# Moving the evictions of a recurrence chain one place in the order of ScalarE and VectorE

### What is the reference?

```python
for l in range(DEPTH):                                   # DEPTH = 2, SEQ = 512, D_MODEL = 2048
    u = x @ w_in[l]
    (cb, cc, ch, cg, cq, ckv, kpe, mg, rcols, rg) = _split(u, IN_SIZES)
    y_conv = _short_conv_branch(cb, cc, ch, cg, conv_w[l])
    y_mla  = _mla_branch(cq, ckv, kpe, mg, ...)
    y_rwkv = _rwkv7_branch(rcols, rg, ...)               # 8 heads of 64: the recurrence below
    mix = jnp.concatenate([y_conv, y_mla, y_rwkv], axis=-1)
    x = _layer_norm(DEEPNORM_ALPHA * x + mix @ w_out[l], ln_g[l], ln_b[l])

def step(state, inp):                                    # over 512 positions
    r_t, w_t, k_t, v_t, a_t, b_t = inp
    sa = jnp.einsum('bhvk,bhk->bhv', state, a_t)
    state = state * w_t[:, :, None, :] + sa[..., None] * b_t[:, :, None, :] + v_t[..., None] * k_t[:, :, None, :]
    return state, jnp.einsum('bhvk,bhk->bhv', state, r_t)
```

### What does the change do?

On both engines the same number of `weave` calls stays, but most of those in the recurrence move from ahead of an eviction to behind it. On VectorE the eviction of LT goes ahead of the first step, the second step goes from the middle of the mask products to behind the first X, and in and behind the levels one step less stands ahead of each eviction of XT, X, AV, A and G. On ScalarE one step less stands ahead of each eviction of Z, W and of what follows; U keeps its place. At the meeting ScalarE copies the first four tiles of `mix_hi` (the convolution's) before it meets the other engines, not after.

```diff
             V.wait_ge(GR.after("masks", l))
+            V.tt(LT, bank("LT"), bc(strictT, m3, 1), MUL).then_inc(*VR.step("LT", *u))
             weave(V)
-            V.tt(LT, bank("LT"), bc(strictT, m3, 1), MUL).then_inc(*VR.step("LT", *u))
             V.tt(Lm, bank("L"), bc(strict, m3, 1), MUL).then_inc(*VR.step("L", *u))
...
-            weave(V)
             V.tt(RK, bank("RK", C), bc(inclT, [P, HC, C], 1), MUL).then_inc(*VR.step("RK", *u))
...
             V.tt(X, X, bc(ident, m3, 1), ADD).then_inc(*VR.step("X", *u, 1))
+            weave(V)
             for m in LEVELS:
-                weave(V, 2)
+                weave(V)
                 V.wait_ge(PR.after("XT", *u, m))
...
                 V.tt(XT, XT, side.of("XT", *u, m).rearrange("p (a b) -> p a b", b=P), ADD).then_inc(*VR.step("XT", *u, m))
+                weave(V)
                 if m < 32:
-                    weave(V)
...
                     V.tt(X, X, side.of("X", *u, m).rearrange("p (a b) -> p a b", b=P), ADD).then_inc(*VR.step("X", *u, m))
-            weave(V, 2)
+                    weave(V)
+            weave(V)
             V.cp(AV, bank("AV")).then_inc(*VR.step("AV", *u))
...
             V.tt(GT, bank("G", C), rch[:, half * HC:half * HC + HC, :], ADD).then_inc(*VR.step("G", *u))
+            weave(V)
...
             for m in LEVELS:
-                weave(E)
                 E.act(ZT, bank("Z", m), ACT.Copy).then_inc(*SR.step("Z", *u, m))
-                weave(E, 2 if m < 32 else 1)
-            weave(E)
+                weave(E, 3 if m < 32 else 2)
             E.act(Wt, bank("W"), ACT.Copy).then_inc(*SR.step("W", *u))
             weave(E, 2)
             E.act(U_rw, bank("U"), ACT.Copy).then_inc(*SR.step("U", *u))
...
-            weave(E, 2)
+            weave(E, 3)
...
+            for k in range(GRAIN):
+                E.wait_ge(VR.after("conv", l, k))
+                E.act(mhi[:, k, :], mix[:, k, :], ACT.Copy).then_inc(*SR.step("mix_high", l, k))
             SR.note("all", "mla", l)
             meet(E, "mla", l)
...
             for k in range(KT):
-                E.act(mhi[:, k, :], mix[:, k, :], ACT.Copy).then_inc(*SR.step("mix_high", l, k))
+                if k >= GRAIN:
+                    E.act(mhi[:, k, :], mix[:, k, :], ACT.Copy).then_inc(*SR.step("mix_high", l, k))
```

### What did one profiled run look like?

The page is one execution under the profiler, slowest core; times in us unless marked ns, Lnnn a source line. Parts: engine busy times, 40 slices in busy tenths (PEclk is TensorE's granted clock), DMA queues, the critical chain, the costliest instruction groups (busy, mean ns, idle before and its releaser), DMA issues.

```text
span 3862.7 us, 45334 instructions
## 1 busy us (share of the span) xinstructions
PE 3750.9 (97%) x18532; PEld 2993.8 (78%) x18532; DVE 1888.5 (49%) x3373; ACT 1364.8 (35%) x2514; POOL 350.2 (9%) x363
## 2 busy tenths in 40 slices
PE   8999999999998999999999998999999999999999
PEld 6888878666786888878766786877888777787887
DVE  5453554333556453544333667556944445544432
ACT  4232332333325332332333433332243444443322
POOL 2211112000121211112000240000000000000000
PEclk9999999999999999999999999999999999999999
DMA  4111111111222111111111223533333332234433
GB/s 149 55 55 55 55 45 65 66 60 49 77 93 74 55 55 55 55 55 55 66 57 53 73 91 115 142 108 115 114 120 119 138 104 104 88 128 144 138 134 115
DMA packets 89743, 337.50 MB, mean 87 GB/s; under 512 B 25664, under 2 KB 26048, under 8 KB 57920
## 3 DMA queue, kind: packets, MB, share of 16 engines
q1 hardware_dynamic: 89536, 334.61, 25.9%
HBM read 303.12 MB, written 31.46 MB: 87 GB/s over the span
## 4 chain that ended last, share of the span: by engine, by line
PE 87%; DVE 9%; ACT 3%; issue 1%; DMA 1%; SPq 0%; ACTq 0%; DVEq 0%
PE bank L151 85%; DVE weights_lo L159 2%; PE bank L154 2%; DVE BP L159 1%; DVE Z L159 1%; DVE mix L159 1%; ACT weights_hi L192 1%; DMA ld_bc<-in_bc 0%; ACT L192 0%; DVE xlo L159 0%; DVE diff L159 0%; ACT wide_tmp L192 0%; ACT carried L192 0%; DVE tmp_p L159 0%; DVE carried L159 0%
## 5 line engine op out<-in xcount | busy, mean ns | idle before, releaser
L151 PE MATMUL bank<-xhi,weights_hi 128*128 128x512 f32 x3072 | 1281.2, 417 | 42.3 <-DVE xlo L159 21.2
L159 DVE TENSOR_TENSOR weights_lo<-weights,weights_hi 128x512 fp32r<-128x512 f32 x976 | 694.6, 715 | 1128.5 <-ACT weights_hi L192 1124.3
L151 PE MATMUL bank<-xhi,weights_lo 128*128 128x512 f32 x3072 | 1206.7, 393 | 0.0
L151 PE MATMUL bank<-xlo,weights_hi 128*128 128x512 f32 x3072 | 1203.3, 392 | 0.0
L192 ACT ACTIVATE weights_hi<-weights 128x512 fp32r<-128x512 f32 x976 | 609.8, 627 | 1053.2 <-PE bank L151 1049.9
L151 PEld LDWEIGHTS bank<-xhi,weights_hi 128*128 128x128 f32 x3072 | 583.1, 190 | 172.9 <-issue 48.6
L151 PEld LDWEIGHTS bank<-xhi,weights_lo 128*128 128x128 f32 x3072 | 579.3, 189 | 128.3
L151 PEld LDWEIGHTS bank<-xlo,weights_hi 128*128 128x128 f32 x3072 | 582.8, 190 | 102.0 <-issue 6.3
L151 PEld LDWEIGHTS bank<-mix 128*128 128x128 f32 x1792 | 232.7, 191 | 40.6 <-ACT mix L192 14.5
L151 PE MATMUL bank<-mix 128*128 128x128 f32 x1792 | 237.5, 275 | 14.9 <-ACT mix L192 10.4
L151 PE MATMUL bank<-mix_hi,weights_hi 128*128 128x512 f32 x512 | 206.4, 403 | 8.6 <-DVE mix_lo L159 7.2
(11 more groups left out here) (399 smaller groups left out, 4118.3 us busy)
## 6 DMA issues: line engine op xcount, KB each, us to landing
weights<-in_wide SPq DMA_DIRECT2D x244, 1024.0 KB, 4.9
blocks<-in_narrow SPq DMA_DIRECT2D x20, 512.0 KB, 3.8
spill<-cos SPq DMA_DIRECT2D x36, 256.0 KB, 2.0
spill<-sin SPq DMA_DIRECT2D x36, 256.0 KB, 2.0
head<-spill SPq DMA_DIRECT2D x32, 256.0 KB, 3.7
gate<-spill SPq DMA_DIRECT2D x32, 256.0 KB, 2.7
x_scratch<-mix SPq DMA_DIRECT2D x16, 256.0 KB, 5.6
ld_bc<-in_bc SPq DMA_DIRECT2D x16, 256.0 KB, 5.1
```

The source lines that it names most:

```text
L151: return Nothing() if self.e is None else self.e.matmul(o, lhsT, rhs, start=start, stop=stop)
L159: return Nothing() if self.e is None else self.e.tensor_tensor(o, a, b, op)
```

### How fast was the old version?

| | |
|---|---|
| time, median of 3 (lowest to highest) | 3864.25 us (3864.15 to 3864.36) |
| profiled execution, its own time | 3864.22 us |
| its span, granted clock | 3862.7 us, 0.991 |
| TensorE busy | 3750.9 us (97%) |
| weight loads (overlap TensorE) | 2993.8 us (78%) |
| VectorE busy | 1888.5 us (49%) |
| ScalarE busy | 1364.8 us (35%) |
| GpSimd busy | 350.2 us (9%) |
| share of the chain that ended last, by engine | TensorE 87%, VectorE 9%, ScalarE 3%, issue 1%, DMA 1% |

### Faster or slower?

The kernel now needs 0.93% less time.

| | before | after |
|---|---|---|
| time, median | 3864.31 us (3864.15 to 3864.62, 4 runs) | 3828.71 us (3826.7 to 3829.64, 4 runs) |
| ratio, 95% interval | | 0.9907 (0.989 to 0.9924) |
| span of the profiled execution, granted clock | 3862.7 us, 0.991 | 3828.1 us, 0.992 |
| TensorE busy | 3750.9 us | 3741.9 us |
| ScalarE, VectorE busy | 1364.8, 1888.5 us | 1363.7, 1873.7 us |

What follows compares the result with a forecast made beforehand. The prediction took TensorE to bound the kernel, busy 3750.9 of 3862.7 us, so only its waits could be won: 3864.25 - 12.5 (recurrence) - 2 (meeting) = about 3850 us, between 3842 and 3858.

Steps and rivals of the forecast that it cites:

- Z, ready long before: Recurrence: ScalarE takes the wide result before evicting Z; TensorE idles 1.18 us, and with Z ahead this wait goes.
- the delay: Split of weights waits behind an eviction; split up to three grains ahead, a half-grain step's delay should not reach TensorE.
- the rival loss: VectorE's second step later, banks freed later: 1.2 us in each of 16 half units, 19 us lost, 3869 us; slower: 0.05.
- three kinds: TensorE's waits for evictions of Z (ScalarE), XT and G (VectorE): 12.4 + 3.2 + 3.2 = 18.8 us over the span.
- The discount: Recurrence: three quarters of about 17 us taken as gone, 12 to 13 us; some chains late for another reason.
- the 17 us that it put into the recurrence: The part of the 18.8 us of waits lying in the recurrence's stretches, about 17 us; some ScalarE waits lie outside.
- The meeting: Wait for `mix_lo`, 7.2 us in two layers: `mix_hi` copied ahead saves VectorE's idle 1.17 and about 0.8, 2 us.

### Why was the prediction wrong?

The forecast was a gain of 14.5 us, to 3850 us and not below 3842; the kernel went from 3864.31 to 3828.71 us, a gain of 35.6 us. The mechanism was the forecast one, but its sum was too small.

**The main cause of the measured outcome.** TensorE's waits for the evictions of the recurrence went away, because ScalarE and VectorE, whose instructions run in the order of the program, no longer do their part of the wide step behind a batch before they evict that batch: 22 waits, 24.5 us by their rows and 30.3 us by the starts of TensorE's matmuls, of 34.6 us between the two profiled spans. It was shown by putting the orders back one at a time in the changed kernel. With VectorE's order as before the kernel took 3846.13 us, with ScalarE's 3843.54 us, against 3828.71 us with both changed, and each time the waits of that engine came back and those of the other stayed away (ScalarE's row is 12.4 us in 11 waits again, as before).

**What was right.** That TensorE bounds the kernel and the change can win only its waits; that Z, ready long before, was held up by the wide result that ScalarE took first (1.18 us of TensorE's idle time at one such place, none after); that weights split three grains ahead leave slack for the delay (wait for the low part of the weights 21.6 us before, 21.1 after); and that the rival loss, wide results that leave their banks too late, would not come.

**The step that failed: the list of waits that would go.** The prediction counted three kinds, for ScalarE's `mix` and VectorE's `mix` and `states`, 18.8 us over the span. It left out the eviction of AV, a batch behind the doubling levels, which the same edit moves. Its wait stood in the list of TensorE's waits before as `tokens`, 6.6 us in 4 waits, the sixth row of 19. AV's tile shares its name with the tiles around it, so the row alone does not say which eviction it was. With this one eviction moved and nothing else, the kernel took 3852.56 us beside 3865.86 us. Nor did the prediction count 2.4 us marked "issue", which were ScalarE's too. That is 9.0 us left out.

**The discount was wrong.** Of the 17 us that it put into the recurrence, the prediction took three quarters, 12 to 13 us, in the belief that some chains would be late for another reason. Of the three kinds 10.3 + 3.2 + 2.0 = 15.5 us went, and of those in the recurrence only two waits for `states`, 0.6 us each, stayed.

**The price of a wait was too low.** The prediction priced a wait by its row. With ScalarE's order put back, one wait of 1.66 us by its row cost 1.91 us from wide matmul to wide matmul, and the 22 waits together cost 30.3 us where their rows say 24.5. These 5.8 us stand in TensorE's busy time, which fell by 9.0 us with the same instructions. The Trainium skill, in "Perfetto Trace Analysis", section "Tensor Engine Instruction (MATMUL, LD_WEIGHTS)", says that the end of a matmul in a profile is an estimate and not an observed drain; in "TensorE: Matmul & The Clock Gate", section "Step-by-step: what each phase is for", it says that one matmul drains while the next one fills. This trace agrees in so far as the rows overlap. A wide matmul's row lasts 0.39 us and the next one starts 0.23 us after its start, so the last one before a wait counts about 0.16 us of the lost time as busy; the other 0.1 us is in the batch behind the wait, which at that wait took 0.91 us from its start to the next wide matmul, and 0.81 us without a wait.

**The meeting was over-sized.** The prediction gave it 2 us, since VectorE would find `mix_hi` ready. ScalarE makes all four copies before it meets the others, and VectorE's idle time only fell from 1.17 to 0.66 us in the first layer. In the second it fell from 0.81 to 0.66 us. TensorE's wait went from 7.2 to 6.6 us. With the copies alone moved the kernel took 3865.68 us beside 3865.86 us, a ratio of 0.9999 (0.999 to 1.0008); the traces show the smaller size, since these runs alone would leave room for 2 us.

**The sum, as it should have been.** 24.5 us of waits, 5.8 us for their real price and 0.6 us at the meeting are 30.9 of the 34.6 us between the two profiled spans. Another 1.2 us is the net difference at matmuls that ran at another level of the clock in the two traces. The remaining 2.5 us lie scattered over the span, some of it in the second block, which the change does not touch, and their cause stays open.

### What carries over to other kernels?

When an edit moves a whole chain of operations, list every row of TensorE's waits first and ask of each which operation ends it, before adding any: tiles that share a name, and rows marked "issue", can be part of the same chain. Price a wait by the distance between starts of matmuls, with and without it, and not by its idle row. Where an engine serves both a chain and a stream with slack, let it serve the chain first as soon as the chain's batch is done: here a step's delay of the stream cost nothing (21.6 us of waits for it before, 21.1 after).

### What did the runs show of the hardware?

Behind the longest wait of the kernel before (1.9 us for `tokens`, at 617.65 us), which followed two shorter ones, TensorE's granted clock was below its full level. Two stretches around it, before (from and to, the length in us, the busy time and number of instructions of TensorE, its weight loads, VectorE, ScalarE and GpSimd, the granted clock, and the DMA's share and GB/s):

```profile
606.00:620.00 14.00, 11.53 (x67) 9.50 (x66) 4.42 (x7) 4.45 (x9) 1.30 (x1) 0.96 0.01 1
620.00:630.00 10.00, 10.00 (x59) 8.92 (x58) 4.49 (x9) 1.70 (x5) 0.00 (x0) 0.89 0.32 105
```

and the stretch of the same instructions after, in which TensorE is busy throughout:

```profile
592.60:606.60 14.00, 14.00 (x88) 12.35 (x87) 6.69 (x10) 5.25 (x10) 1.44 (x2) 1.00 0.17 69
```

At the low level (1.2 GHz instead of 2.4) wide matmuls started 0.43 us apart there, at the full level 0.23 us: six of them cost 1.2 us. Waits of 1.7, 0.6 and 1.9 us within 24 us (at 594.1, 610.9 and 617.7), none of them long, came ahead of this dip. They are not enough to bring it about, though. In the second layer the kernel before has the same three waits (1.7, 0.6 and 1.9 us, at 1767.0, 1783.8 and 1790.6), with TensorE as busy as in the first, and there the clock stayed at its full level:

```profile
1779.00:1793.00 14.00, 11.55 (x69) 9.55 (x68) 4.34 (x7) 4.54 (x9) 1.29 (x1) 1.00 0.01 1
1793.00:1803.00 10.00, 10.00 (x67) 9.02 (x65) 4.49 (x9) 1.97 (x5) 0.00 (x0) 1.00 0.30 107
```

What decides between the two is not shown. Over the whole span the clock changed little: 0.991 before and 0.992 after. At the second layer's meeting the matmuls behind the pause ran at the full level after and at the low one before, but the 204 us from there on took no less time (204.3 us before, 204.6 after). The change moved the dips more than it lessened them.
